# A transformer block on eight cores: latents computed between the tiles of the next block's first norm

**Profiler page.** How to read it: one execution, slowest core, us unless ns; L and a number is a source line. 1 busy time by engine, 2 the same in 40 slices (tenths; PEclk the granted TensorE clock), 3 DMA queues, 4 the chain that set the end, 5 groups by cost and what they waited for, 6 DMA issues and landing times.

```text
span 3519.9 us, 59962 instructions; the slowest of 8 cores (3495.6 to 3519.9 us)
## 1 busy us (share of the span) xinstructions
PE 3038.6 (86%) x21808; PEld 1677.8 (48%) x21808; DVE 1487.7 (42%) x2417; ACT 1325.4 (38%) x1793; POOL 409.1 (12%) x616
## 2 busy tenths in 40 slices
PE   2898887887899799999938988778879997999998
PEld 1354444444544346648423544444445443475484
DVE  3655455455334311112836654454553343111128
ACT  3476354455422210110734754544554222101116
POOL 2000001001110111111320000010111101101113
PEclk9899989999999899999959999899999998999999
DMA  7001101001343656465260011010022436665642
GB/s 163 13 2 31 13 7 19 7 7 12 32 43 72 112 74 87 64 82 87 102 154 13 2 31 13 7 19 7 7 20 25 41 84 102 80 82 72 81 76 97
DMA packets 270077, 180.06 MB, mean 51 GB/s; under 512 B 99042, under 2 KB 255458, under 8 KB 268772
## 3 DMA queue, kind: packets, MB, share of 16 engines
q0 software_dynamic: 252224, 113.00, 26.5%
q1 hardware_dynamic: 17572, 63.22, 5.4%
HBM read 272.40 MB, written 16.78 MB: 82 GB/s over the span
## 4 chain that ended last, share of the span: by engine, by line
PE 72%; DVE 11%; issue 7%; ACT 4%; DMA 3%; POOL 2%; DVEq 0%; SPq 0%; ACTq 0%; POOLq 0%
PE ps L448 51%; PE ps L576 7%; PE ps L640 7%; PE ps L611 4%; ACT pt L867 3%; DVE rt L1083 2%; PE ps L432 1%; DMA wslot<-w_ffn_up 1%; DVE ubf L1082 1%; DMA xsA<-x 1%; DVE onm L1115 1%; DVE QT L1089 1%; DVE KT L1089 1%; DVE onm L1130 1%; PE ps L585 1%
## 5 line engine op out<-in xcount | busy, mean ns | idle before, releaser
L867 ACT ACTIVATE pt<-ps 128x1024 bf16<-128x1024 f32 (+1 forms) x960 | 813.2, 894 | 621.1 <-PE ps L611 361.2
L448 PE MATMUL ps<-h2T,wslot 128*128 128x512 bf16 x2816 | 613.4, 381 | 46.5 <-DMA wslot<-w_ffn_up 46.5
L448 PEld LDWEIGHTS ps<-h2T,wslot 128*128 128x128 bf16 x2816 | 276.4, 98 | 381.1 <-issue 53.0
L640 PEld LDWEIGHTS ps<-Vbuf,pt 128*128 128x128 bf16 x6528 | 397.8, 104 | 107.9 <-issue 39.1
L640 PE MATMUL ps<-Vbuf,pt 128*128 128x129 bf16 (+1 forms) x6528 | 445.8, 222 | 0.9 <-DVE onm L1119 0.7
L611 PE MATMUL ps<-QT,KT 64*128 64x512 bf16 (+7 forms) x1920 | 371.2, 358 | 45.3 <-ACT pt L867 40.6
L895 ACT ACTIVATE sg<-ps 128x512 f32<-128x512 f32 x176 | 105.1, 597 | 649.2 <-PE ps L448 649.1
L576 PE MATMUL ps<-hT,wslot 128*128 128x512 bf16 x1024 | 290.3, 415 | 65.0 <-DVE QT L1089 28.2
L1204 DVE TENSOR_TENSOR hid<-ps,sg 128x512 bf16<-128x512 f32 x176 | 121.7, 691 | 531.2 <-PE ps L448 506.9
L448 PE MATMUL ps<-hT,wslot 128*128 128x512 bf16 (+1 forms) x1408 | 320.8, 382 | 0.0
L448 PE MATMUL ps<-wslot,hid 128*128 128x256 bf16 x2816 | 310.0, 273 | 0.0
(11 more groups left out here) (137 smaller groups left out, 3115.4 us busy)
## 6 DMA issues: line engine op xcount, KB each, us to landing
wslot<-w_ffn_gate POOLq DMA_DIRECT2D x44, 512.0 KB, 5.8
wslot<-w_ffn_up POOLq DMA_DIRECT2D x44, 512.0 KB, 7.6
wslot<-w_ffn_down POOLq DMA_DIRECT2D x16, 1408.0 KB, 11.9
wslot<-w_in POOLq DMA_DIRECT2D x64, 256.0 KB, 5.3
xsA<-x SPq DMA_DIRECT2D x32, 512.0 KB, 5.2
xsD<-x SPq DMA_DIRECT2D x32, 512.0 KB, 3.8
y<-ys SPq DMA_DIRECT2D x32, 512.0 KB, 2.7
Ct<-rope_tabs SPq DMA_DIRECT2D x4, 1024.0 KB, 8.8
```

The source lines that it names most:

```text
L448: ins = e.matmul(out, lhsT=lh, rhs=rh, start=i == 0, stop=i == n - 1)
L640: ins = e.matmul(out, lhsT=p[:, c0:c0 + 128], rhs=vv, start=begin, stop=True, skip_group_check=True)
L867: e.activation(out=p, in_=sc, func=AF.Exp, scale=SC_M if kind == "m" else SC_D).then_inc(back[r], 1)
```

**Old kernel.**

- time, median of three: 3546.16 us (3524.82 to 3713.14)
- the profiled execution: its own time: 3521.45 us
- its span on the slowest core: 3519.9 us (cores: 3495.6 to 3519.9)
- mean granted TensorE clock of the cores: 0.948 to 0.952
- TensorE busy: 3038.6 us (86%)
- VectorE, ScalarE, GpSimd busy: 1487.7, 1325.4, 409.1 us
- chain that ended last: TensorE 72%, VectorE 11%, issue 7%, ScalarE 4%, DMA 3%
- first sequence: first transposes, first latent group: 29.4 us, 80.3 us
- second sequence: the same: 1770.9 us, 1832.4 us
- bytes moved from 24 to 70 us: 179 GB/s; a tile is 512 KB, the two tables 1024 KB each

**Reference program.**

```python
def rmsnorm(x, g):
    xf = x.astype(jnp.float32)
    y = xf * lax.rsqrt(jnp.mean(xf * xf, axis=-1, keepdims=True) + NORM_EPS)
    return (y * g.astype(jnp.float32)).astype(x.dtype)

# x (16, 2048, 1024); c_q 384, c_kv 256 and k_rope 32 columns are the "latents"
h = rmsnorm(x, attn_norm[i])
proj = jnp.einsum('bsd,dc->bsc', h, w_in[i])
dq, dk, dv, cq, ckv, kr, ga, gb = jnp.split(proj, IN_SPLIT_POINTS, axis=-1)
...
q = jnp.einsum('bsr,rc->bsc', rmsnorm(cq, q_norm[i]), w_uq[i])
kv = jnp.einsum('bsr,rc->bsc', rmsnorm(ckv, kv_norm[i]), w_ukv[i])
k_rope = apply_rope(kr[:, :, None, :], MLA_ROPE_DIM, MLA_ROPE_THETA)[:, :, 0, :]
# then two attentions, gates, output projection, a SwiGLU FFN, the per-layer embedding, a final norm
```

**Modification.** Norm and latents become one loop on TensorE, ScalarE and VectorE. From the fifth tile on, each tile is followed by one or two latent groups of the block before (`LAT_AT`: two, one, two, one), and the second of every four tiles also by the sums of the block before that; four more rounds without tiles finish the last block. The latents now use banks 0 to 2 in turn and bank 3 for the sums. Buffers of the norm and of the last stage move in the arena; before the second sequence's first norm ScalarE waits until the results of the first are stored. In the first sequence the tables are asked for after the fourth tile and ahead of the fifth.

```diff
-        xsA = [at("xsA%d" % i, R0 + (96 + 4 * i) * KB, [128, D], F32) for i in range(3)]
-        gbcA = at("gbcA", R0 + 116 * KB, [128, D], F32)
-        hnA = [at("hnA%d" % i, R0 + (120 + 2 * i) * KB, [128, D], BF16) for i in range(2)]
-        junkA = at("junkA", R0 + 126 * KB, [128, D], BF16)
+        xsA = [at("xsA%d" % i, R0 + (106 + 4 * i) * KB, [128, D], F32) for i in range(3)]
+        gbcA = at("gbcA", R0 + 137 * KB, [128, D], F32)
+        hnA = [at("hnA%d" % i, R0 + (157 + 2 * i) * KB, [128, D], BF16) for i in range(2)]
+        junkA = at("junkA", R0 + 118 * KB, [128, D], BF16)
...
-        gbcG = at("gbcG", R0 + 136 * KB, [128, D], F32)
-        gfb = at("gfb", R0 + 140 * KB, [128, D], F32)
+        gbcG = at("gbcG", R0 + 118 * KB, [128, D], F32)
+        gfb = at("gfb", R0 + 122 * KB, [128, D], F32)
...
-        junkY = at("junkY", R0 + 124 * KB, [128, D], BF16)
+        junkY = at("junkY", R0 + 141 * KB, [128, D], BF16)
...
-        ys = [at("ys%d" % i, R0 + (108 + 4 * i) * KB, [128, D], F32) for i in range(2)]
+        ys = [at("ys%d" % i, R0 + (96 + 4 * i) * KB, [128, D], F32) for i in range(2)]
...
+        LAT = (5, 0, 1, 2, 3, 4)
+        LAT_AT = ((0, 1), (2,), (3, 4), (5,))
... TensorE
+                def latent(tb, n):
                     cs = slice(tb * 512, (tb + 1) * 512)
-                    for t in range(4 * tb, 4 * tb + 4):
-                        wait_tile(("nA", s, t))
-                    for n, j in enumerate((5, 0, 1, 2, 3, 4)):
-                        b = (6 * tb + n) % 4
...
+                    if n == 0:
+                        if tb == 0:
+                            wait_w(("lat", s))
+                        for t in (4 * tb + 2, 4 * tb + 3):
+                            wait_tile(("nA", s, t))
+                    b = n % 3
+                    use(("lat", s, tb, j), b)
...
+                for t in range(NT + 4):
+                    if t < NT:
+                        transposes(("nA", s, t), s, "A", t)
+                    tb = t // 4 - 1
+                    if tb > 0 and t % 4 == 1:
+                        sums(tb - 1)
+                    for n in LAT_AT[t % 4] if tb >= 0 else ():
+                        latent(tb, n)
                 sums(NB - 1)
... ScalarE
+                if s:
+
+                    for i in range(2):
+                        e.wait_ge(d_y[i], 16 * 8 * s)
+                for t in range(NT + 4):
+                    if t < NT:
+                        e.wait_ge(d_xsA[t % 3], xs_count(s, t))
+                        squares(s, "A", t)
+                    if t % 2 and t < NT:
+                        norm_out("A", s, t - 1, hT[:, :, (t - 1) * 128:t * 128])
+                    tb = t // 4 - 1
+                    if tb > 0 and t % 4 == 1:
+                        norms(tb - 1)
+                    for j in [LAT[n] for n in LAT_AT[t % 4] if tb >= 0]:
+                        if j < 5:
+                            b = filled(("lat", s, tb, j))
+                            e.activation(out=sqs[tb % 2][j], in_=bk(b), func=AF.Square).then_inc(l_sq, 1)
                 norms(NB - 1)
... VectorE
+                e.wait_ge(d_gbc, 16 * (3 * s + 1))
+                for t in range(NT + 4):
+                    if t < NT:
+                        normed(s, "A", t)
+                    if t and t % 2 == 0 and t <= NT:
+                        norm_out("A", s, t - 1, hT)
+                    tb = t // 4 - 1
...
+                    if tb > 0 and t % 4 == 1:
+                        norms(tb - 1)
+                    for j in [LAT[n] for n in LAT_AT[t % 4] if tb >= 0]:
...
+                            e.wait_ge(l_sq, (s * NB + tb) * 5 + j + 1)
+                            b, _, _ = B.at[("lat", s, tb, j)]
+                            e.tensor_scalar(out=latT[:, j, cs], in0=bk(b), scalar1=vecs[:, 16 + j:17 + j], scalar2=None,
+                                            op0=ALU.mult).then_inc(back[b], 1)
... loads (SyncE)
                     for t in range(NT):
                         x_tile(s, t)
-                    tables(0)
+                        if t == 3:
+                            tables(0)
...
-                filled(("gu", s, 1, 10, 1, 1, 1))
+                filled(("pt", s, 3))
                 e.dma_start(out=gbcG[:], in_=g_ple_d.partition_broadcast(128)).then_inc(d_gbc, 16)
```

More of the change, by code:

```diff
@@ L127, in build_program @@
         lamt = const("lamt", [128, 4, 64], F32)
-        lprod = const("lprod", [128, 2, 64], F32)
         lsm = const("lsm", [128, 8], F32)
@@ L152, in build_program @@
         brow = at("brow", R0, [128, D], F32)
+        lprod = at("lprod", R0 + 8 * KB, [128, 2, 64], F32)
         bhi = at("bhi", R0 + 4 * KB, [128, D], BF16)
-        xsA = [at("xsA%d" % i, R0 + (96 + 4 * i) * KB, [128, D], F32) for i in range(3)]
-        gbcA = at("gbcA", R0 + 116 * KB, [128, D], F32)
-        hnA = [at("hnA%d" % i, R0 + (120 + 2 * i) * KB, [128, D], BF16) for i in range(2)]
-        junkA = at("junkA", R0 + 126 * KB, [128, D], BF16)
+        xsA = [at("xsA%d" % i, R0 + (106 + 4 * i) * KB, [128, D], F32) for i in range(3)]
+        gbcA = at("gbcA", R0 + 137 * KB, [128, D], F32)
+        hnA = [at("hnA%d" % i, R0 + (157 + 2 * i) * KB, [128, D], BF16) for i in range(2)]
+        junkA = at("junkA", R0 + 118 * KB, [128, D], BF16)
+        assert R0 + 161 * KB <= 207872
         z = Z
@@ L434, in transposes @@
                 i.then_inc(full[TRP], 1)
-            def pe_norm(s, st):
-                for t in range(NT):
-                    transposes(("n" + st, s, t), s, st, t)
             def wait_tile(key):
@@ L449, in group, with pe_norm_latents @@
                 ins.then_inc(done, 1)
-            def pe_latents(s):
+            def pe_norm_latents(s):
                 wl, wkr = w_lat(s)
-                wait_w(("lat", s))
                 def sums(tb):
@@ L465, in sums @@
                         group(bk(5 + n), [(ones[:], sqs[tb % 2][j]) for j in js], full[5 + n])
-                    use(("ssv", s, tb), TRP)
+                    use(("ssv", s, tb), 3)
                     for t in range(4):
                         for j in (3, 4):
-                            ins = e.matmul(bk(TRP)[:, t:t + 1], lhsT=sqs[tb % 2][j][:, t * 128:(t + 1) * 128],
+                            ins = e.matmul(bk(3)[:, t:t + 1], lhsT=sqs[tb % 2][j][:, t * 128:(t + 1) * 128],
                                            rhs=ones[:, 0:1], start=j == 3, stop=j == 4, skip_group_check=True)
-                    ins.then_inc(full[TRP], 1)
@@ L473, in pe_latents @@
-                for tb in range(NB):
+                    ins.then_inc(full[3], 1)
+                def latent(tb, n):
                     cs = slice(tb * 512, (tb + 1) * 512)
-                    for t in range(4 * tb, 4 * tb + 4):
-                        wait_tile(("nA", s, t))
-                    for n, j in enumerate((5, 0, 1, 2, 3, 4)):
-                        b = (6 * tb + n) % 4
[L479 to L486, removed]
+                    j = LAT[n]
+                    if n == 0:
[6 more added lines that the diff above has]
+                    if j < 5:
+                        group(bk(b), [(wl[:, c, j * 128:(j + 1) * 128], hT[:, c, cs]) for c in range(8)], full[b])
+                    else:
+                        group(bk(b)[64:96, :], [(wkr[:, c, :], hT[:, c, cs]) for c in range(8)], full[b])
+                    w_last[("lat", s)] = B.at[("lat", s, tb, j)][:2]
@@ L769, in pe_prog @@
             for s in range(nseq):
-                pe_norm(s, "A")
-                pe_latents(s)
+                pe_norm_latents(s)
                 pe_vm(s)
@@ L808, in squares, with act_norm_e, act_norm_latents @@
                              accum_out=nstat[:, c:c + 1]).then_inc(n_sq, 1)
[L810 to L821, removed]
+            def act_norm_e(s):
+                for t in range(NT):
+                    gone(("d", s, t, 1))
+                    squares(s, "E", t)
+                    if t >= 2 and t % 2 == 0:
+                        norm_out("E", s, t - 2, h2T[:, :, (t - 2) * 128:(t - 1) * 128])
+            def act_norm_latents(s):
                 def norms(tb):
@@ L937, in act_prog @@
             for s in range(nseq):
-                act_norm(s, "A", hT, 1, NT)
-                act_latents(s)
+                act_norm_latents(s)
                 act_vm(s)
@@ L945, in act_prog @@
                 act_c(s)
-                act_norm(s, "E", h2T, 2, NT - 2)
+                act_norm_e(s)
                 act_f(s)
@@ L984, in norm_out, with dve_norm_latents @@
                               in_=ptr_bf.rearrange("p (c t) -> p c t", c=8)).then_inc(back[b], 1)
[L986 to L994, removed]
+            def dve_norm_latents(s):
                 rr = slice(64, 96)
@@ L1009, in norms @@
                                     op=ALU.mult).then_inc(l_tab, 1)
-                for tb in range(NB):
-                    cs = slice(tb * 512, (tb + 1) * 512)
[L1013 to L1026, removed]
```

(22 more changed lines are left out.)

**Outcome.** The edit cost 2.5% of the run time.

The changed kernel takes 3617.17 us against 3535.49 us (medians of four each); the ratio is 1.0248 (95% interval 1.0206 to 1.029). The profiled execution took 3616.82 us, its span 3615.3 us on core 3; before, 3521.45 and 3519.9 (core 7; 3516.7 on core 3).

What follows compares the result with a forecast made beforehand. TensorE was taken as busiest over the span, but a ring of ScalarE, VectorE and TensorE as the limit where the change acts. 3,522 us plus 62 (ring), 12 (tables) and 44 (low clock) gave 3,640, range 3,585 to 3,700.

Steps and rivals of the forecast that it cites:

- the ring: Where norm tiles and latents alternate: ScalarE, VectorE and TensorE wait on each other, losing about 62 us over two sequences, full clock.
- the tables: First sequence: 2 MB of tables loaded ahead of the fifth tile cost near 12 us at 179 GB/s.
- the low clock: Latents between norm tiles: at granted clock 0.50, 62 us more over six blocks, of which 44 was taken.
- keeps the overlap away: Norm and latents interleaved: overlap not expected; 3.74 us from a tile's squares to its transposes, about 0.9 more on even tiles.
- A block of four tiles: Norm tiles with latents behind them: 35 to 37 us per block where norm and latents took 25.3.
- the forecast's lower bound of the clock: Alternating stretch: granted clock 0.50, as beside the transposes before; a latent group then takes 3.5 us.
- The overlap could at best win 74 us: Latents laid over the norm: three of four blocks could at best vanish, 37 us per sequence, 74 in all.

**Why the prediction was right, and which terms were too large.**

**The main cause: ScalarE, VectorE and TensorE wait for each other in a ring that the new order makes.** Each engine works through its own program in order. After the change ScalarE squares a tile of the norm only after the latents placed beside the tile before, VectorE scales it behind its copies of those latents, and TensorE computes latents only after it has transposed their tile. TensorE waits 4.4 us ahead of every odd tile and 5.1 of nearly every even one, and from the fifth tile to the last sums a sequence takes 135 to 137 us instead of 88 to 90: 94 us of the 98.6 that the span grew by on one and the same core. Letting ScalarE and VectorE run one tile ahead of the latents, with nothing else touched, took the kernel from 3617 to 3495.8 us, 0.8% under the kernel before. Putting all tiles ahead of all latents again, with all moved buffers, banks and loads kept, gave 1.0026 (0.9995 to 1.0056) of the time before.

The prediction added 62 us for the ring at full clock, 12 for the tables and 44 for the low clock to 3,522 us and so came to 3,640; 3617 lies inside its range of 3,585 to 3,700. The mechanism is the one it named. No single term makes the 23 us by which it was too high: each was somewhat too large. Point by point:

- *An order in which three engines wait for each other keeps the overlap away.* Right. 3.74 us were forecast from a tile's squares to its transposes; 3.79 was measured. A block of four tiles, forecast at 35 to 37 us at full clock, took 38 to 42.
- *The ring costs 62 us at full clock.* Nearly right: TensorE's idle time from the fifth tile to the last sums grew by 57 us in the two sequences.
- *The clock costs up to 62 us more, of which a good part, 44, was taken.* Somewhat too large: TensorE's busy time for the same 344 matmuls of the same stretch grew by 37 us. 0.50, as beside transposes alone, was the forecast's lower bound of the clock; 0.74 to 0.77 was granted. Sixteen matmuls, two groups of latents, took 4.87 to 6.02 us, where they take 3.62 at 2.4 GHz, so the clock rose within them, and some of the transposes behind a wait started at the higher level (0.61 us instead of 1.01). TensorE was expected to be busy less than half the time; it was 55%, because slower matmuls fill more of it.
- *The tables ahead of the fifth tile cost near 12 us.* Too large: the fifth tile came 5.9 us later after the first than before (20.15 against 14.27 us), and with the norm first and the tables early the latents started 6.7 us later (86.27 against 79.60 us). Where the rest went was not tested.
- *The overlap could at best win 74 us.* Wrong, though it is in no term of the sum. It takes the latents of three blocks off the time, as if they could run beside the norm; but the norm's transposes and the latents are both TensorE's work, and only its idle time can be filled. In the stretch before, that was 24.1 and 27.5 us in the two sequences, 51.5 in all. By an estimate from the same rows it is some 60 us if the transposes of the 24 tiles inside it also go from 1.01 to 0.61 us each. With ScalarE and VectorE one tile ahead, 31 us of the stretch were won: TensorE's idle time fell to 23 us and its busy time by 3. What is left is mostly waits of up to 2.9 us ahead of even tiles.
- *Not in the sum:* the wait for stored results lengthened the pause before the second sequence by 7.0 us, and the first tiles after it came 7.3 us sooner: no net cost. With all tiles ahead of the latents again and this wait kept, it was 125.5 us from the end of the first sequence's matmuls to the end of the second's latents, against 125.6 before.

On the clock, the Trainium skill ("TensorE: Matmul & The Clock Gate", section "HAM oscillation — how this bites in real kernels") describes bursts of matmuls, separated by waits, that fall back to the low clock again and again. The trace agrees: 0.74 to 0.77 with waits of 4.4 to 5.1 us between bursts, 0.98 to 1.00 in the same matmuls without them, though most bursts here were low only in part.

The Trainium skill ("Perfetto Trace Analysis", section "Optimization Strategy") says that a kernel whose busiest engine changes over time may gain from interleaving those stretches, which is what the change does. The runs agree only where the interleaved order lets ScalarE and VectorE run ahead: 0.9923 of the time before with it, 1.0248 without. The same section says that a gap repeating on the engine that should be busy can mean too few buffers. Here it didn't: the gap of 4.4 to 5.1 us mostly went with the same buffers, by order alone.

The split into 57 us of idle and 37 of busy time says where the time shows, not what each would be without the other; that stays open. Ten extra matmuls in each wait raised the clock from 0.77 to 0.86 and brought the time to 3606 and 3608.5 us, some 10 us less; they left 2.2 to 3.2 us of idle each time, and a run at full clock throughout was not made. Letting VectorE alone run ahead was not tried either.

**What to carry to other kernels.**

When two stages are interleaved on engines that execute in order, write down for one round which instruction of each engine waits for which, and follow it until it returns to its start: if it does so within one round, the stages are chained and not overlapped, and the round costs the sum of the latencies. The cure here was skew: the stage that feeds the next round goes ahead of the one that drains this round, on every engine that the ring passes through. Doing so on ScalarE alone gave 30 us, on ScalarE and VectorE 121. Ten filler matmuls in each wait left the ring's wait as long as it was and gave some 10 us, with a clock of 0.86 instead of 0.77.

And when the most that an overlap can win is estimated, take the idle time of the engine that has work in both stages, 51.5 us here, and not the length of the shorter stage, 74.

**What the hardware showed beyond the forecast.**

- With bursts of 3 to 7 us and waits of 4.4 to 5.1 us between them, the clock was neither low nor high throughout but changed inside the bursts: two groups of latents took 4.87 to 6.02 us where an undivided run at 2.4 GHz takes 3.62, and the granted clock averaged 0.74 to 0.77. With ScalarE alone running ahead the waits were 2.9 to 3.6 us and it was 0.72 all the same; the shorter wait alone didn't raise it.
- The last store of the first sequence's results took long to land: VectorE finished the tile at 1821.66 us and ScalarE, waiting for the stores, went on at 1831.22, 9.6 us later, beside a median of 2.7 us from issue to landing for these stores on the page. In the four experiments, which have the same wait, it was 8.5 to 10.1 us. The tables (2 MB) and the weights of the next sequence were asked for in that time; that they are what delays the store was not tested:

```profile
1820.38 1.28 DVE L1248 SCALAR_TENSOR_TENSOR ys<-x,stat,gfb 128x1024 f32<-128x1024 f32 x1 [1.04 <-DMA y<-ys]
...
1822.12 1.27 SPq L1430 DMA_DIRECT2D Ct<-rope_tabs  x1
...
1831.22 1.06 ACT L818 ACTIVATE junkA<-xsA 128x1024 bf16<-128x1024 f32 x1 [13.64 <-DMA y<-ys]
```
